# Value projection turned, query copies ahead of a gate's split, and rotary products ahead of their sums, in the even layer of a two-block transformer kernel

### What does this kernel compute?

```python
def mla_swa_layer(x, positions, g_in, w_in, g_q_a, w_q_up, g_kv_a, w_kv_up, sinks, w_out):
    B, S, _ = x.shape
    h = rms_norm(x, g_in)
    z = h @ w_in
    cq, ckv, kpe, q_s, k_s, v_s, gate = split_cols(z, EVEN_SPLITS)
    q = (rms_norm(cq, g_q_a) @ w_q_up).reshape(B, S, MLA_HEADS, MLA_NOPE + MLA_ROPE)
    q_nope, q_pe = q[..., :MLA_NOPE], q[..., MLA_NOPE:]
    kv = (rms_norm(ckv, g_kv_a) @ w_kv_up).reshape(B, S, MLA_HEADS, MLA_NOPE + MLA_V)
    k_nope, v_m = kv[..., :MLA_NOPE], kv[..., MLA_NOPE:]
    ang = rope_angles(positions, MLA_ROPE)
    q_pe = apply_rope_2(q_pe, ang[:, :, None, :])
    k_pe = apply_rope_2(kpe, ang)[:, :, None, :]
    ...
    o_mla = causal_block_attention(qm, km, v_m)
    o_swa = sliding_window_sink_attention(...)      # uses q_s, k_s, v_s (2 kv heads of 64)
    o = jnp.concatenate([o_mla.reshape(B, S, -1), o_swa.reshape(B, S, -1)], axis=-1)
    return x + (o * jax.nn.silu(gate)) @ w_out
```

### What was edited?

Three edits in the even layer. The values of the local heads are projected turned (128 features by 256 tokens, one bank, as the keys are), copied to SBUF, and turned back by two transposes after the query projection; ScalarE's scaled copies of them come after the gate's high parts. ScalarE takes the query banks out before the high parts of gate `g1`, two banks ahead of each two pieces. VectorE does all four products of each query bank first, writing the second products into tiles of their own, and frees the bank; the difference and the sum are then one instruction each for all heads and both tiles of tokens.

```diff
--- before.py
+++ after.py
@@ -403,9 +403,11 @@
     QST = reg(12800, 4, 256)
     KST = reg(3584, 2, 256)
     VS = reg(14080, 2, 128)
+    VST = reg(10752, 256)
     CT = (regr(1024 + 256, 3, 256), extra(2048, 3))
     KP = col(64).rearrange("p (t f) -> p t f", t=2)
     rtmp = reg(13824, 2, 8, 16)
+    rtmp2 = [reg(11008, 2, 128), reg(1024, 2, 128)]
     cs, sn = rcs[:, 0, :, :], rcs[:, 1, :, :]
     QK = reg(2048, 2, 8, 96)
     KM = reg(8192, 2, 8, 96)
@@ -1093,12 +1095,18 @@
             for m_, (l_, r_) in enumerate(products(("e", "kvs"), HE, k, slice(0, 128), slice(0, 256), swap=True)):
                 m = pe.e.matmul(PS[:, b, 0:256], l_, r_, start=(k == 0 and m_ == 0), stop=(k == 7 and m_ == 2))
         m.then_inc(*pe.mark("kst"))
-        for i in range(2):
-            project(pe, ("vs", i), ("e", "kvs"), HE, i, 128, o=128, final=i == 1)
+        b = banks.take("vst", ALL6)
+        pe.wait_ge(banks.was["vst"])
+        for k in range(8):
+            for m_, (l_, r_) in enumerate(products(("e", "kvs"), HE, k, slice(128, 256), slice(0, 256), swap=True)):
+                m = pe.e.matmul(PS[:, b, 0:256], l_, r_, start=(k == 0 and m_ == 0), stop=(k == 7 and m_ == 2))
+        m.then_inc(*pe.mark("vst", used(("e", "kvs"))))
         pe.wait_ge(*[out_of(("ct", kk)) for kk in range(3)])
         for i in range(2):
             for o, w in ((0, 480), (480, 288)):
                 project(pe, ("qup", i, o), ("qup",), CT, i, w, ks=range(2), o=o)
+        pe.wait_ge("vst rows")
+        transposes(pe, "vs", ALL6, [VST[:, 128 * i:128 * i + 128] for i in range(2)])
         for i in range(2):
             for o in range(2):
                 project(pe, ("kvup", i, o), ("kvup",), (CT[0][:, 2:3, :], CT[1][:, 2:3, :]), i, 512, ks=range(1), o=512 * o,
@@ -1140,7 +1148,7 @@
             turn(side)
             if n:
                 if A2[n - 1]["part"] == "swa":
-                    pe.wait_ge(out_of(("vs", 0)), out_of(("vs", 1)))
+                    pe.wait_ge(out_of("vs"))
                     values_flipped(pe, "e", A2[n - 1], n - 1, A2_PT, 2,
                                    lambda s, h: VS[:, s, 64 * (h // 4):64 * (h // 4) + 64])
                 else:
@@ -1618,20 +1626,24 @@
             t = dve.e.scalar_tensor_tensor(out=XT[:, k, :], in0=XT[:, k, :], scalar=c_gf[:, k:k + 1], in1=RB[:, 1, :],
                                            op0=ALU.mult, op1=ALU.mult)
         t.then_inc(*dve.mark("x2"))
+        qt2 = [rtmp2[n].rearrange("p i (h f) -> p i h f", h=8) for n in range(2)]
         kt2 = [rtmp[:, a, 0:2, :] for a in range(2)]
         dve.wait_ge(("rcs", 0), ("rcs", 1), "za norm")
         rope(dve, "kp", KP[:, :, 0:16], KP[:, :, 16:32], ZA[:, :, 384:400], ZA[:, :, 400:416], cs, sn, sn, cs, kt2)
-        before = "kp"
+        dve.wait_ge("kp")
         for i in range(2):
             for o, w, h0, hn in ((0, 480, 0, 5), (480, 288, 5, 3)):
                 v = PS[:, banks.of["qup", i, o], 0:w].rearrange("p (h d) -> p h d", d=96)
-                tm = [rtmp[:, a, 0:hn, :] for a in range(2)]
-                dve.wait_ge(("qk", i, o), before)
-                rope(dve, out_of(("qup", i, o)), QK[:, i, h0:h0 + hn, 64:80], QK[:, i, h0:h0 + hn, 80:96], v[:, :, 64:80],
-                     v[:, :, 80:96], bc(cs[:, i, :], [P, hn, 16], 1), bc(sn[:, i, :], [P, hn, 16], 1),
-                     bc(sn[:, i, :], [P, hn, 16], 1), bc(cs[:, i, :], [P, hn, 16], 1), tm)
-                before = out_of(("qup", i, o))
-        events["qk"] = events[before]
+                x1, x2 = v[:, :, 64:80], v[:, :, 80:96]
+                q, c_, s_ = QK[:, i, h0:h0 + hn, :], bc(cs[:, i, :], [P, hn, 16], 1), bc(sn[:, i, :], [P, hn, 16], 1)
+                dve.wait_ge(("qk", i, o))
+                dve.e.tensor_tensor(q[:, :, 64:80], x1, c_, ALU.mult)
+                dve.e.tensor_tensor(qt2[0][:, i, h0:h0 + hn, :], x2, s_, ALU.mult)
+                dve.e.tensor_tensor(q[:, :, 80:96], x1, s_, ALU.mult)
+                dve.e.tensor_tensor(qt2[1][:, i, h0:h0 + hn, :], x2, c_, ALU.mult).then_inc(*dve.mark(out_of(("qup", i, o))))
+        dve.wait_ge(out_of(("qup", 1, 480)))
+        dve.e.tensor_tensor(QK[:, :, :, 64:80], QK[:, :, :, 64:80], qt2[0], ALU.subtract)
+        dve.e.tensor_tensor(QK[:, :, :, 80:96], QK[:, :, :, 80:96], qt2[1], ALU.add).then_inc(*dve.mark("qk"))
         for i in range(2):
             dve.wait_ge("kp")
             t = dve.e.tensor_copy(KM[:, i, :, 64:96], bc(KP[:, i, :], [P, 8, 32], 1))
@@ -2015,16 +2027,19 @@
             act.wait_ge(("ct", kk))
             act.e.activation(CT[0][:, kk, :], PS[:, banks.of["ct", kk], 0:256], ACT.Identity, bias=0.0,
                              scale=g_).then_inc(*act.mark(("ct hi", kk)))
-        for i in range(2):
-            act.wait_ge(("vs", i), "ra", ("rcs", 0), ("rcs", 1))
-            act.e.activation(VS[:, i, :], PS[:, banks.of["vs", i], 0:128], ACT.Copy, scale=ra_[:, i:i + 1]).then_inc(
-                *act.mark(out_of(("vs", i))))
-        hi_all(act, ("e", "g1"))
+        act.wait_ge("vst", ("rcs", 0), ("rcs", 1))
+        copy_out(act, "vst", VST, PS[:, banks.of["vst"], 0:256], "vst rows")
         for i in range(2):
             for o, w, h0, hn in ((0, 480, 0, 5), (480, 288, 5, 3)):
                 v = PS[:, banks.of["qup", i, o], 0:w].rearrange("p (h d) -> p h d", d=96)
                 act.wait_ge(("qup", i, o))
                 act.e.activation(QK[:, i, h0:h0 + hn, 0:64], v[:, :, 0:64], ACT.Copy).then_inc(*act.mark(("qk", i, o)))
+            hi_piece(act, ("e", "g1"), 4 * i)
+            hi_piece(act, ("e", "g1"), 4 * i + 2)
+        act.wait_ge("vs", "ra")
+        for i in range(2):
+            t = act.e.activation(VS[:, i, :], PS[:, banks.of["vs"], 128 * i:128 * i + 128], ACT.Copy, scale=ra_[:, i:i + 1])
+        t.then_inc(*act.mark(out_of("vs")))
         for i in range(2):
             for o in range(2):
                 v = PS[:, banks.of["kvup", i, o], :].rearrange("p (h d) -> p h d", d=128)
```

### Where does the old version spend its time?

One profiled execution on the slowest core, in us unless ns is written; L12 is line 12 of the kernel. 1 busy time (PEld: TensorE's weight loads), 2 busy tenths in 40 slices (PEclk: granted clock), 3 DMA queues, 4 the chain that ended last, 5 costly groups with the idle time before them and its releaser, 6 DMA issues.

```text
span 1391.1 us, 15269 instructions
## 1 busy us (share of the span) xinstructions
PE 990.3 (71%) x6645; PEld 509.5 (37%) x6645; DVE 403.7 (29%) x972; ACT 239.6 (17%) x482; POOL 81.3 (6%) x74
## 2 busy tenths in 40 slices
PE   5998987666666655656765655555656789899987
PEld 3855832212211111111111111111111688799875
DVE  4866411011011110101001010110101467775584
ACT  3535110000000000000000000000000345643452
POOL 1300000000020000000000000000000043200020
PEclk9999999879886888888768688888878799999999
DMA  9995889999999999999999999999999343144311
GB/s 397 388 379 221 344 364 429 426 428 428 426 427 428 428 428 428 427 428 428 428 426 429 428 428 429 427 427 428 426 427 429 153 160 122 61 182 158 145 61 46
DMA packets 34771, 482.47 MB, mean 347 GB/s; under 512 B 3854, under 2 KB 3856, under 8 KB 5520
## 3 DMA queue, kind: packets, MB, share of 16 engines
q1 hardware_dynamic: 34240, 479.92, 82.5%
q10 hardware_dynamic: 288, 1.05, 0.2%
q0 software_dynamic: 176, 0.53, 0.1%
HBM read 480.43 MB, written 1.05 MB: 346 GB/s over the span
## 4 chain that ended last, share of the span: by engine, by line
DMA 57%; PE 32%; DVE 6%; ACT 3%; issue 1%; SPq 0%; POOL 0%; POOLq 0%; DVEq 0%; ACTq 0%
DMA ring<-in_t_w 55%; PE PS L500 7%; PE PS L488 6%; PE PS L998 6%; PE PS L1044 2%; DMA ring<-in_t_mod 2%; ACT S L613 2%; PE PS L679 1%; PE PS L477 1%; PE PS L580 1%; PE PS L986 1%; PE PS L775 1%; PE PS L797 1%; DVE S L594 1%; PE PS L913 1%
## 5 line engine op out<-in xcount | busy, mean ns | idle before, releaser
L998 PE MATMUL PS<-ring,S 128*32 128x512 f32 x2016 | 321.5, 771 | 217.9 <-DMA ring<-in_t_w 215.3
L1044 PE MATMUL PS<-ring,S 128*32 128x512 f32 x1008 | 170.1, 809 | 106.7 <-DMA ring<-in_t_w 97.9
L998 PEld LDWEIGHTS PS<-ring,S 128*32 128x32 f32 x2016 | 62.8, 126 | 456.0 <-DMA ring<-in_t_w 338.5
L506 DVE COPY S<-PS 128x512 f32<-128x512 f32 (+2 forms) x47 | 32.1, 683 | 310.7 <-PE PS L1044 291.6
L500 PE MATMUL PS<-SR,RR 128*128 128x256 f32 x736 | 117.4, 285 | 1.2 <-DVE ab L1424 0.9
L1044 PEld LDWEIGHTS PS<-ring,S 128*32 128x32 f32 x1008 | 33.1, 128 | 225.8 <-DMA ring<-in_t_w 151.3
L500 PEld LDWEIGHTS PS<-SR,RR 128*128 128x128 f32 x736 | 103.7, 189 | 2.6 <-DVE ab L1424 1.2
L452 ACT ACTIVATE RR<-ring 128x1024 fp32r<-128x1024 f32 (+3 forms) x95 | 89.3, 1000 | 39.4 <-DMA ring<-in_t_e_a 18.2
L1540 DVE TENSOR_SCALAR S<-PS,KC 128x256 f32<-128x256 f32 x16 | 7.7, 484 | 277.9 <-PE PS L1028 277.9
L458 DVE TENSOR_TENSOR RR<-ring,RR 128x1024 fp32r<-128x1024 f32 (+2 forms) x76 | 84.2, 1156 | 8.5 <-ACT RR L452 8.5
L488 PE MATMUL PS<-RR,SR 128*128 128x512 f32 (+4 forms) x296 | 83.3, 393 | 3.8 <-DVE S L523 3.8
(11 more groups left out here) (305 smaller groups left out, 982.3 us busy)
## 6 DMA issues: line engine op xcount, KB each, us to landing
ring<-in_t_w SPq DMA_DIRECT2D x189, 2048.0 KB, 31.4
ring<-in_t_mod SPq DMA_DIRECT2D x12, 2048.0 KB, 12.9
ring<-in_t_out SPq DMA_DIRECT2D x6, 2048.0 KB, 7.8
S<-in_t_w SPq DMA_DIRECT2D x3, 2048.0 KB, 12.3
ring<-in_t_e_g SPq DMA_DIRECT2D x2, 2048.0 KB, 8.3
ring<-in_t_o_q SPq DMA_DIRECT2D x2, 2048.0 KB, 7.9
ring<-in_t_o_k SPq DMA_DIRECT2D x2, 2048.0 KB, 8.5
ring<-in_t_o_v SPq DMA_DIRECT2D x2, 2048.0 KB, 8.2
```

Source lines behind the costliest of these rows:

```text
L506: lane.e.tensor_copy(dst, src).then_inc(*lane.mark(out_of(key), *names))
L998: m = pe.e.matmul(PS[32 * j:32 * j + 32, b, :], expert_rows(2 * k + kk, e_, e_ + 1), place[name, e_, k][:, kk, 512 * j:512 * j + 512], sta ...
L1044: m = pe.e.matmul(PS[q:q + 32, b, :], HT[e_ % 2][:, 128 * s + 32 * j:128 * s + 32 * j + 32], place["w2", e_, j][:, s, 512 * dh:512 * dh + ...
```

### How fast was the old version?

| what | value |
|---|---|
| time, median of 3 | 1394.73 us |
| profiled execution | 1392.89 us, span 1391.1 us |
| TensorE (PE) busy | 990.3 us (71%) |
| VectorE (DVE) busy | 403.7 us (29%) |
| ScalarE (ACT) busy | 239.6 us (17%) |
| GpSimd (POOL) busy | 81.3 us (6%) |
| chain that ended last | DMA 57%, PE 32%, DVE 6%, ACT 3% |
| landing of a gate's weights (`e_g`, 2048 KB), median from the issue | 8.3 us |

### What was predicted before the run?

TensorE's projections lead into the attention; GpSimd's split then bounds the gate, whose first part gains 4 to 5.5 us. Later work keeps its length and moves forward: 4.5 us taken in all, giving 1390.2 us, range 1387.3 to 1393.6.

### Faster or slower?

Run time stayed within half a per cent, down by 0.31%.

The changed kernel takes 1391.68 us against 1395.99 us, medians of 22 runs each; the ratio is 0.9969, with a 95% interval of 0.9960 to 0.9978, or 3.1 to 5.6 us less (the interval times 1396). Single executions of either kernel spread over 7 to 8 us, and by chance both profiled ones have a span of 1391.1 us: the profiled run of before was a quick one (1392.89 us), that of after took 1392.85 us. So the stretch of the change is compared here from its own start, not by the span.

What follows compares the result with a forecast made beforehand.

Steps and rivals of the forecast that it cites:

- The main cause: Query banks before the gate: freed without waiting for VectorE's sums, removing the whole delay of about 8 us before the gate's products.
- The limit: Gate's last products: wait for GpSimd's split, only about 0.7 us sooner, ending near 1144.3; gain 4 to 5.5 us.
- the value projection's end: TensorE, local heads' values: about 2.8 us plus two transposes estimated at 0.3 us, so 2.3 us earlier.
- The mis-sized term: Gate's first part on TensorE: ends near 1149 instead of 1153.5, a gain of 4 to 5.5 us.
- the landing of the gate's weights: Before GpSimd's split: weights land at about 1133.7, an estimate, so the split starts only about 0.7 us sooner.
- the 30 products: Gate products left on TensorE after the split: 3.5 us at full clock, about 5 us if the wait lowers it.
- The rival way to slower: VectorE's joined sums and key copies wait up to 2.4 us per GpSimd piece; with low clock 1398 us; slower 0.05.

### Why was the prediction right, and where it was off?

The forecast was 1390.2 us, 4.5 us less than the 1394.73 us then known, within 1387.3 to 1393.6; measured were 1391.68 us, 4.3 us less than 1395.99 us. That the two gains lie so close is partly luck: in the stretch of the change the two pairs of traces show 2.1 and 4.1 us.

**The main cause holds.** In the kernel before, each query bank was freed only after a difference and a sum in VectorE that read SBUF alone. GpSimd was then subtracting the gate's low part in pieces of 2.35 us, and such a sum ended where a piece ended: one of 80 columns took 2.37 us. With GpSimd idle, from 1144.96 to 1148.57 us in the same trace, the sum of a later bank, of the same width, took 0.24 us:

```profile
1145.85 0.24 DVE L521 TENSOR_TENSOR S<-S 128x80 f32<-128x80 f32 x1
...
1147.05 0.49 DVE L1637 COPY S<-st 128x256 f32<-128x256 f32 x2
```

TensorE stood 3.01 us for a bank behind the long sums, and the gate's products began late. Freeing the bank after the four products, which read PSUM and took 0.20 to 0.24 us each throughout, ends that: the gate's first product came 8 us sooner after the keys' first (13.0 us for 20.9), as forecast. With this edit alone the kernel took 1392.72 us against 1395.24 us (ratio 0.9979, 0.9966 to 0.9992); with this edit taken out of the change it took 1395.73 us (0.9998, 0.9984 to 1.0012), and TensorE stood 3.23 and 3.58 us behind the sums. The Trainium skill, in SBUF — State Buffer, "Who interferes with whom", says that a VectorE instruction with two SBUF inputs contends with a GpSimd instruction that reads SBUF, and one with at most one SBUF input outside the 2-port modes does not; the traces agree in both halves (2.4 to 2.6 us for sums that met a whole piece, 0.20 to 0.24 us for the products from PSUM). The two key copies, with one SBUF input each, waited as well (4.83 us beside GpSimd, 0.49 us without); in which mode they ran, the traces do not show.

**The limit was foreseen.** The prediction said that the gate's last products would wait for GpSimd's split, so that only 4 to 5.5 of the 8 us of delay would be gained. They did wait: TensorE stood 1.55 us at each of the last two pieces. With three quarters of the split taken away, and the low part left out of the products, the kernel fell to 1388.61 us (0.9940, 0.9919 to 0.9962, 4 executions), and the gate's 48 products ran through in 5.75 us.

**Of the turned values and the query order no gain is seen.** The prediction put the value projection's end 2.3 us earlier and then let the split decide. TensorE did finish it in 2.88 instead of 5.32 us, but GpSimd's split started only 0.4 us sooner after the keys' first product (9.44 us against 9.82), and without the early freeing of the banks the turned values and the query order together gained nothing (0.9998). With ScalarE's order alone put back 3.2 us of gain were left, not distinguishable from 4.3. The turned values were never tried by themselves, nor taken back alone; 4.3 us for the whole change and 2.9 us for the early freeing alone have overlapping intervals, so what the two other edits add to it stays open.

**The mis-sized term is the end of the gate.** The end of the gate's first part was put near 1149 on the clock of the first trace of before. Shifted to the same start, it came at 1151.4 and 1150.4 in the two traces. Two things were short. The split took 9.82 us for 9.38, and began 0.3 us later than estimated, so it ended about 0.7 us late. The reason given for its start was wrong too: the landing of the gate's weights was to set it, but in the changed kernel ScalarE copies two query banks out before the first high part, and the second of them was ready only when TensorE had filled it. With ScalarE's high parts put back ahead of the queries, ScalarE did wait 1.23 us for the weights, and the split began 8.76 us after the keys' first product, against 9.44: that is the 0.7 us sooner that the weights allow and the new order holds back. And the 30 products took 6.32 and 5.32 us at granted clocks of 0.56 and 0.68, where 3.5 to 5 us were allowed; at 1.00 they took 3.7 us in two other kernels. So the stretch gave 2.1 and 4.1 us, in the mean 3.1, less than the 4 to 5.5 us forecast. The whole-kernel gain of 4.3 us has an interval that reaches down to 3.1 us; whether the last 1.2 us is chance or gained elsewhere stays open. The way from the attention's first values product to the last layer's value projections was 125.1 and 125.3 us before and 124.7 and 126.1 us after, so nothing is seen there.

**The rival way to slower did not come, though parts of it did.** It was that the joint sums and the key copies wait out GpSimd's pieces, and that the keys' last part then comes after the gate. The joint sums took 2.64 and 2.60 us and the two key copies 4.83 us beside GpSimd, as feared, but they ended at 1148.6, before the query transposes at 1152.3. Where the clock stayed high (with ScalarE's order put back, or with the early freeing of the banks as the only edit) the last transposes did wait 0.8 us behind them.

### What carries over to other kernels?

When an accumulator bank is released by a short chain, look at what the chain's last links read. Put everything that reads the bank first, release it, and leave the SBUF-only rest for later, above all if GpSimd is working through a long list at that time. Then ask which producer the consumer meets next: here a split of four pieces of 2.4 us, with the low clock behind its waits, took back 5.7 and 3.9 us, in two pairs of traces, of the 7.9 us by which the gate's products began earlier. For shortening TensorE's own work ahead of it no gain was measured.

### What did the runs show that was not expected?

Under a row of GpSimd pieces without a gap, each SBUF-only VectorE instruction ends just after a piece ends, whatever its size. Right behind another such instruction that is a whole piece: 80 columns took 2.37 and 256 columns 2.60 us (0.24 us with GpSimd idle, and 0.42 us when begun 0.04 us ahead of a piece). Begun in the middle of a piece they took 1.15 to 1.99 us, and beside pieces of 0.94 us one of 256 columns took 0.96 us. Two key copies of 256 columns took 4.83 us, against 0.49 us for both with GpSimd idle. Joining four differences and four sums into one of each could therefore spare up to six such waits. That gain was not collected here: three sums met pieces before the change, and two sums and two copies after it, since they now fall entirely beside the split. And GpSimd's pieces grew only from 2.35 to 2.45 us.

TensorE's granted clock was lower (0.56 and 0.68) under the last gate products in both traces of the changed kernel, where three waits, of 0.39 us and twice 1.54 or 1.55 us, stood before them, between groups of six products. It was 1.00 in the two kernels whose gate began later and waited less (once 1.24 us with ScalarE's order put back, 0.18 and 1.54 us with the early freeing of the banks as the only edit). These are four traces, and the cause was not tried by itself. What it costs in the whole kernel is not shown either: the medians are 1392.58 us with ScalarE's order put back and 1391.68 us for the changed kernel, but the clock of this stretch is known for one and two executions of them.
